# Summing the last squares of a row block on VectorE, and summing and rooting later on TensorE, at eight layer borders

## What was changed

At the eight borders, DVE adds the two halves of the 512 columns of half 1's squares (tile 7 onto tile 6) in a new instruction, `dve_fold`, behind n = 1 of its half 0. PE then sums one tile in place of two (`pe_folded`, one `pe_add` call in place of two), and does so behind step 3, not behind step 0. The epsilon on DVE moves from behind n = 1 to behind n = 4, and the row on PE from behind step 2 to behind step 6. `Exit` and half 0's sums are as before.

```diff
@@ HalfSums
+        self.folded = k.marks("out_sq_fold", 1)
+    def dve_fold(self):
+        v, both = self.k.nc.vector, self.squares(1)
+        v.wait_ge(*self.sq[7])
+        v.tensor_tensor(both[:, 0:TH], both[:, 0:TH], both[:, TH:T], ALU.add).then_inc(self.folded.sem)
+    def pe_folded(self):
+        self.k.nc.tensor.wait_ge(*self.folded[0])
+        self.pe_add(self.squares(1), 0, 1, False).then_inc(self.mean.sem)
@@ Entry.dve
                 if half == 0 and n == 0:
                     self.sums.dve_half(1)
                 if half == 0 and n == 1:
+                    self.sums.dve_fold()
+                if half == 0 and n == 4:
                     self.before[1].dve()
@@ Entry.pe_first
         def then(half, i):
-            if (half, i) == (0, 0):
-                self.sums.pe_two(1)
-            if (half, i) == (0, 2):
+            if (half, i) == (0, 3):
+                self.sums.pe_folded()
+            if (half, i) == (0, 6):
                 self.before[1].pe()
```

## What the kernel has to compute

```python
def rms_norm(x, g):
    xf = x.astype(jnp.float32)
    y = xf * lax.rsqrt(jnp.mean(xf * xf, axis=-1, keepdims=True) + EPS)
    return (y * g.astype(jnp.float32)).astype(x.dtype)

for l in range(DEPTH_2):                                  # 2
    y = swiglu_2(rms_norm(x, ffn1_pre_g[l]), ...)
    x = x + 0.5 * rms_norm(y, ffn1_post_g[l])
    y = hybrid_mixer(rms_norm(x, mix_pre_g[l]), ...)
    x = x + rms_norm(y, mix_post_g[l])
    y = memory_xattn(rms_norm(x, xa_pre_g[l]), ...)
    x = x + rms_norm(y, xa_post_g[l])
    y = swiglu_2(rms_norm(x, ffn2_pre_g[l]), ...)
    x = x + 0.5 * rms_norm(y, ffn2_post_g[l])
```

## Baseline

| | us |
|---|---|
| median of 3 runs | 3305.93 |
| lowest, highest run | 3303.62, 3306.16 |
| the profiled execution | 3302.94 |
| its span in the trace | 3301.6 |
| PE busy | 3224.0 |
| DVE busy, ACT busy, POOL busy | 1294.1, 1237.9, 1346.1 |
| granted TensorE clock, share of full | 0.994 |

### One profiled run, no edit

How to read it: one execution, slowest core, us unless ns; L and a number is a source line. 1 busy time by engine, 2 the same in 40 slices (tenths; PEclk the granted TensorE clock), 3 DMA queues, 4 the chain that set the end, 5 groups by cost and what they waited for, 6 DMA issues and landing times.

```text
span 3301.6 us, 45705 instructions
## 1 busy us (share of the span) xinstructions
PE 3224.0 (98%) x17956; PEld 2751.7 (83%) x17956; DVE 1294.1 (39%) x2530; ACT 1237.9 (37%) x2301; POOL 1346.1 (41%) x869
## 2 busy tenths in 40 slices
PE   7999999999999999999999999999999999999998
PEld 6886788888888988889788889888987888798887
DVE  6465343205330334655353304431144564453311
ACT  4454332223222344554433223322344554343321
POOL 3352344452444443344334443444542254144443
PEclk9998999999999999999999999999999999999999
DMA  4221122231322231122222232223331123123222
GB/s 143 77 77 43 67 96 96 90 125 60 102 96 100 83 132 59 56 86 84 71 70 92 97 102 87 96 96 103 109 119 60 40 80 101 39 84 102 96 96 71
DMA packets 81236, 287.31 MB, mean 87 GB/s; under 512 B 8960, under 2 KB 11392, under 8 KB 80640
## 3 DMA queue, kind: packets, MB, share of 16 engines
q1 hardware_dynamic: 80016, 280.55, 25.0%
q10 hardware_dynamic: 1008, 3.84, 0.3%
HBM read 282.26 MB, written 2.10 MB: 86 GB/s over the span
## 4 chain that ended last, share of the span: by engine, by line
PE 91%; DVE 3%; ACT 2%; POOL 2%; issue 1%; DMA 1%; ACTq 0%; DVEq 0%; POOLq 0%
PE bank L264 23%; PE bank L266 23%; PE bank L265 23%; PE bank L272 4%; PE bank L273 4%; PE bank L274 4%; PE bank L1331 2%; PE bank L1307 2%; PE bank L1318 2%; POOL wlo L258 1%; PE bank L3081 1%; PE bank L659 1%; ACT whi L244 1%; DVE stat L1378 1%; DVE att_s L1374 0%
## 5 line engine op out<-in xcount | busy, mean ns | idle before, releaser
L258 POOL TENSOR_TENSOR wlo<-raw,whi 128x256 fp32r<-128x256 f32 (+2 forms) x778 | 1224.0, 1588 | 1607.0 <-ACT whi L244 1571.3
L264 PE MATMUL bank<-hhi,whi 128*128 128x512 f32 x2160 | 862.2, 399 | 10.2 <-DVE hlo L490 4.4
L265 PE MATMUL bank<-hlo,whi 128*128 128x512 f32 x2190 | 855.5, 391 | 0.0
L266 PE MATMUL bank<-hhi,wlo 128*128 128x512 f32 x2160 | 844.8, 391 | 0.0
L244 ACT ACTIVATE whi<-raw 128x1024 fp32r<-128x1024 f32 x504 | 503.0, 1033 | 343.1 <-PE bank L266 273.6
L264 PEld LDWEIGHTS bank<-hhi,whi 128*128 128x128 f32 x2160 | 407.5, 189 | 93.0 <-issue 12.1
L265 PEld LDWEIGHTS bank<-hlo,whi 128*128 128x128 f32 x2190 | 413.3, 189 | 80.9 <-issue 1.0
L266 PEld LDWEIGHTS bank<-hhi,wlo 128*128 128x128 f32 x2160 | 406.6, 188 | 85.9
L266 PE MATMUL bank<-ff_ahi,wlo 128*128 128x512 f32 x660 | 257.1, 390 | 0.0
L264 PE MATMUL bank<-ff_ahi,whi 128*128 128x512 f32 x660 | 257.1, 390 | 0.0
L265 PE MATMUL bank<-ff_alo,whi 128*128 128x512 f32 x630 | 245.4, 390 | 0.0
(11 more groups left out here) (416 smaller groups left out, 5637.9 us busy)
## 6 DMA issues: line engine op xcount, KB each, us to landing
raw<-wstream SPq DMA_DIRECT2D x516, 512.0 KB, 3.5
raw<-wstream SPq DMA_DIRECT2D x20, 256.0 KB, 3.0
xa_v<-memT ACTq DMA_DIRECT2D x2, 1024.0 KB, 4.8
outT<-x SPq DMA_DIRECT2D x4, 512.0 KB, 2.8
consts<-consts SPq DMA_DIRECT2D x1, 1062.0 KB, 13.3
x<-xT ACTq DMA_DIRECT2D x2, 512.0 KB, 8.5
x<-xT SPq DMA_DIRECT2D x2, 512.0 KB, 7.3
m_lw<-lru_w ACTq DMA_DIRECT2D x1, 544.0 KB, 3.6
```

Source lines behind the costliest of these rows:

```text
L258: last = g.tensor_tensor(h.lo[:, o:o + step], h.raw[:, o:o + step], h.hi[:, o:o + step].bitcast(F32), ALU.subtract)
L264: t.matmul(out, l[0], r[0], start=start, stop=False)
L265: t.matmul(out, l[0], r[1], start=False, stop=False)
L266: return t.matmul(out, l[1], r[0], start=False, stop=stop)
```

## On the chip

The edit hardly moved the run time (+0.34%).

| | before | changed |
|---|---|---|
| median of runs, us | 3304.77 (6 runs) | 3317.37 (6 runs) |
| lowest, highest | 3301.02, 3306.16 | 3313.83, 3318.28 |
| the profiled execution, its span | 3302.94, 3301.6 | 3316.89, 3315.6 |
| granted clock of that execution | 0.994 | 0.992 |

The changed kernel is slower: the ratio of its times to those before is 1.0034, with a 95% interval of 1.0024 to 1.0045. That is 8 to 15 us; the forecast was 9.1 on top of 3305.9 and the median lies in the stated range.

The account below looks back on a forecast made before the run. PE, with 91% of the chain that ended last, was taken as the bound. Seven post borders at 1.23 us plus 0.45 in the final one gave 9.1 us, added to the 3305.93 median: 3315.0 us, range 3308 to 3318.5.

Parts of the forecast that it names:

- The removed sums are worth nothing: Behind step 0 of half 0: dropping two calls (0.9 us) gains nothing, as PE is held at step 1 anyway.
- low 1: The low part of tile 1, made by DVE; step 1 needs it and was seen starting 0.06 us behind it.
- The sum behind step 3, 0.45: On PE in half 0: no wait hides the one call there, costing 0.45 us in each of eight borders.
- The add on DVE, 0.34 and hidden: New add behind tile 2's add: 0.34 us, low 2 still ahead of step 2; upper bound 0.69, PE losing 0.3.
- A: Moment when PE starts step 1 of half 0 in a border, 1118.95 us in the first post border; times count from it.
- "DVE doesn't wait": Epsilon behind n = 4: DVE reaches it at about A + 5.9, after the sum ends at about A + 4.9.
- The late row: Row behind step 6 makes half 1 late: post borders lose 1.23 us, the sum's 0.45 included; the final border 0.45.
- step 1 carries 0.1 more: Step 1 of half 0 takes 0.1 us above a step's 1.44, so step 2 starts at A + 1.54.
- The sum.: Total over the borders: 7 x 1.23 + 0.45 = 9.1 us slower.
- The clock in the borders: No clock drop in PE's new idle stretches; the rival, 1.2 GHz for one step each, 23 us more, had chance 0.02.

Follow-up runs that it names:

- only the row late: Kernel before with one edit: the row of half 1 behind step 6, not step 2; no fold, both calls kept; 3314.58 us, ratio 1.0032.
- the changed kernel's second profile: The changed kernel run once more, unchanged, for a second profile and more times; 3318.18 us, ratio 1.0035.

## Afterwards

### Why the prediction was right

- **The removed sums are worth nothing: right.** Step 1 still starts 0.05 behind low 1, and PE's idle gap stands where the sums stood (forecast at about 0.8 us in every border; it is 1.71 in the final one, where the wait for the squares is in it). Moving the squares behind tile 1's high part (6.6 us less) shows what held it.
- **The sum behind step 3, 0.45: right.** The final border, which has no other cost, loses 0.46; one call behind step 2 costs 0.44 to 0.50 and two cost 0.88 to 0.91.
- **The add on DVE, 0.34 and hidden: right.** It holds DVE from 1120.19 to 1120.53, and low 2 ends at A + 1.41, ahead of step 2.
- **"DVE doesn't wait" for the epsilon behind n = 4: wrong.** I had DVE there at A + 5.9; it was there by A + 4.5 and waited 0.44 us. Low 5 came at A + 5.92, still ahead of PE's step 5 at A + 6.31, so the miss cost nothing. It shortened the wait for the row, though: DVE came to it about 0.4 later than I had it and stood for 1.12 us, not 1.6.
- **The late row: right in place, a little small in size.** Scale at A + 9.83 forecast and A + 9.84 measured, step 1 of half 1 at A + 13.28 and A + 13.29. But a post border loses 1.33 behind a feed-forward and 1.38 behind the others, not 1.23. In the first kind 0.10 comes behind step 1: the second matmul after the wait follows the first by 0.22 (1133.28 to 1133.50), not 0.12. My sum counted this restart at A ("step 1 carries 0.1 more") and left it out at the new wait; "only the row late" shows it too, 0.88 against 0.79. The rest is in two borders of the second kind, at 1520 and 2790 us, which lose 1.40: there step 1 of half 1 stood at A + 11.98 before, not at the A + 12.05 that I took for all seven, and it comes at A + 13.27 now.
- **The sum.** 9.1 forecast, 10.0 measured in the borders; the term that was too small is the post border's. The medians differ by 12.6, 3.5 more than forecast: 0.9 of it is from the borders, and the rest goes with executions that spent more time at half clock, which the sum did not have. That the median still lies in the range owes something to the range's width, not to a term for this.
- **The clock in the borders: right.** PE's new idle gaps, of 0.42 to 0.95 us in the post borders and 1.71 in the final one, bring no half-clock stretch at a border in any profile: the granted clock of the changed kernel is 1.00 from 746 to 780 and from 1116 to 1145 us. The rule of the Trainium skill that I weighed ("TensorE: Matmul & The Clock Gate", on HAM oscillation: idle gaps between bursts halve the clock) shows in none of them; of longer gaps the borders tell nothing. The stretch in the memory attention comes behind a place where PE waits three times in a few microseconds (1.12, 0.29 and 0.47 us ahead of the products at 1604.94). The same three waits stand in layer 1 of the kernel before and of the changed kernel's second profile, with the clock whole, so they alone don't bring it.

### What to carry to other kernels

A wait that the profile names ahead of an instruction says what came last there, not what would hold the engine next: look for the next thing the engine needs, and when that is ready, before counting the wait as a gain. Work that stands in the shadow of another wait is free; moved out of it, half of it can cost more than all of it did before. And when a producer of the next phase (here the row for half 1) is moved later, compare its new time not with its old one but with the moment its consumer comes free.

### What the runs showed of the hardware that was not expected

The borders repeat from execution to execution to 0.05 us, while whole times of one kernel spread over 4 to 9 us; mean granted clocks of 0.992 and 0.995 go with medians 5 us apart in the kernel before. A difference of a few us between two kernels is better read from the same stretch of their traces than from their times. A restart of PE after a wait for DVE costs 0.05 to 0.06 us from the end of the producer and 0.1 between the first two matmuls.
